# Rotation partners by ScalarE copies, a split start of the FFN output, and a last norm kept token-major

### What does this kernel compute?

```python
def rope_2d(x):                       # on q and k of the latent tokens only
    def rot(t, p):
        ang = (p[:, None] * inv_freq[None, :]).reshape(bshape)
        cos, sin = jnp.cos(ang), jnp.sin(ang)
        t1, t2 = t[..., :quarter], t[..., quarter:]
        return jnp.concatenate([t1 * cos - t2 * sin, t2 * cos + t1 * sin], axis=-1)
    return jnp.concatenate([rot(x[..., :half], row), rot(x[..., half:], col)], axis=-1)

def swiglu(h, w_in, w_out):
    a, g = jnp.split(h @ w_in, 2, axis=-1)
    return (jax.nn.silu(a) * g) @ w_out

def second_block(x, ...):
    for l in range(DEPTH):
        ...
        x = layer_norm(alpha * x + 0.5 * swiglu_2(x, w_ff2_in[l], w_ff2_out[l]), ln3_g[l], ln3_b[l])
    return x
```

### Which lines change?

The permutation products are gone. Within each query and key tile ScalarE copies the latent half of the two PSUM banks with the partition halves exchanged, VectorE multiplies by cosine and by sine (the table now carries the sign) and adds into `QK`. Some of the modulation work (`RET_QKV_ADA`, transfers of 512 KB and two VectorE passes each) moves from the query and key tiles to the value tiles. `ffn_out` begins with the output blocks 4 to 7 of its first two weight tiles, whose banks are free earlier, and then does blocks 0 to 3. The last layer norm applies gain and bias token-major with rows loaded beforehand and stores three pieces; it has no transposes, no split for a next layer and no dummy weight splits.

```diff
-        RET_QKV_ADA = [0, 2, 1, 2, 1, 2, 1, 2, 1, 1, 1, 1, 1, 0, 0, 0]
+        RET_QKV_ADA = [0, 2, 1, 1, 1, 1, 1, 1, 2, 2, 2, 1, 1, 0, 0, 0]
...
-            sp.wait_ge(block_ready, DC * (NORMS + 1))
-            sp.dma_start(out, X[:, :, LAT]).then_inc(out_done, 16)
+            for n, (tb, some) in enumerate(OUT_PARTS):   # (0, all), (1, first 512), (1, last 512)
+                sp.wait_ge(y_ready, n + 1)
+                sp.dma_start(out[:, tb, some], y_tok[:, tb, some]).then_inc(out_done, 16)
...  ffn_out
-                pe.wait_ge(sums_taken, group(phase, 0, 2))
+                pe.wait_ge(sums_taken, group(phase, 0, 0))
+                for t in range(2):
+                    wait_tile(s0 + t, 0)
+                    part(t, range(4, DC))
+                pe.wait_ge(sums_taken, group(phase, 0, 2))
+                for t in range(2):
+                    part(t, range(4)).then_inc(tile_used, 1)
+                pe.wait_ge(operand_ready, ready)
...  TensorE, beside value tiles 0 to 3
-                    rotated(2 * u)
-                    rotated(2 * u + 1)
...  ScalarE, each query and key tile, ahead of its weight split
+                act.wait_ge(tile_used, s + 1 + SPLIT)
+                b = pair("ret_qkv", u)
+                for to, own in (HALVES, HALVES[::-1]):
+                    ins = nc.scalar.copy(partner_r[to, u % 2], ps[own, b:b + 2, T:TT])
+                ins.then_inc(rot_ready, 1)
...  VectorE, each query and key tile
-                copy(QK[:, bass.ds(i * 8 + 2 * u, 2), :], ps[:, b:b + 2, :]).then_inc(sums_taken, 1)
+                if u == 0:
+                    dve.wait_ge(tables_in, 16)
+                dve.wait_ge(rot_ready, u + 1)
+                other = partner_r[:, u % 2]
+                dve.drain()
+                copy(QK[:, 2 * u:2 * u + 2, CTX], ps[:, b:b + 2, CTX])
+                tt(rtmp[:], ps[:, b:b + 2, LAT], rope_r[:, 0], ALU.mult)
+                tt(other, other, rope_r[:, 1], ALU.mult)
+                dve.drain()
+                tt(QK[:, 2 * u:2 * u + 2, LAT], rtmp[:], other, ALU.add).then_inc(sums_taken, 1)
...  VectorE, last layer norm
+                if final:
+                    stt(y_tok[:, 0], x_tok[:, 0], negmu[:, 0:1], last_rows[:, 0], ALU.add, ALU.mult)
...
+                if final:
+                    dve.wait_ge(rstd_ready, n * 2 + 1)
+                    stt(y_tok[:, 0], y_tok[:, 0], inv_std[:, 0:1], last_rows[:, 1], ALU.mult, ALU.add).then_inc(y_ready, 1)
+                    stt(y_tok[:, 1], x_tok[:, 1], negmu[:, 1:2], last_rows[:, 0], ALU.add, ALU.mult)
+                    dve.drain()
+                    dve.wait_ge(rstd_ready, n * 2 + 2)
+                    for tb, some in OUT_PARTS[1:]:
+                        stt(y_tok[:, tb, some], y_tok[:, tb, some], inv_std[:, 1:2], last_rows[:, 1, some], ALU.mult, ALU.add
+                            ).then_inc(y_ready, 1)
+                    return
```

More of the change, by code:

```diff
@@ L134, in build @@
     expd = at("expd", [P, 2, 4, T], AR + 48)
-    rtmp = at("rtmp", [P, 2, 2, T], AR + 84)
+    rtmp = at("rtmp", [P, 2, T], AR + 84)
+    partner_r = at("partner_r", [P, 2, 2, T], AR + 86)
     att = at("att", [P, 2, 6, T], AR + 84)
@@ L154, in build @@
     unused = at("unused", [P, D], 99, mybir.dt.bfloat16)
+    last_rows = at("last_rows", [P, 2, D], AR + 64)
+    y_tok = at("y_tok", [P, 2, D], AR + 72)
     QK1 = at("QK1", [P, 12, TT], AR)
@@ L240, in build @@
             "lgam_linear", "lgam_curve", "decays_exp", "decays_ready", "lgam_ready"))
-        (rot_ready, rot_taken, att_ready, att_decayed, ho_ready, ho_var, ho_std, ho_normed, ho_turned, ho_copied,
+        (rot_ready, att_ready, att_decayed, ho_ready, ho_var, ho_std, ho_normed, ho_turned, ho_copied,
          ada_taken) = map(sem, (
-            "rot_ready", "rot_taken", "att_ready", "att_decayed", "ho_ready", "ho_var", "ho_std", "ho_normed",
+            "rot_ready", "att_ready", "att_decayed", "ho_ready", "ho_var", "ho_std", "ho_normed",
             "ho_turned", "ho_copied", "ada_taken"))
@@ L275, in build @@
         x_even = sem("x_even")
+        y_ready = sem("y_ready")
         low_ready, halves_added = sem("low_ready"), sem("halves_added")
@@ L308, in build @@
         HO_BANK = [0, 1, 3] * 4 + [4, 5, 6, 4]
+        OUT_PARTS = [(0, slice(0, D)), (1, slice(0, 512)), (1, slice(512, D))]
         def score_bank(r):
@@ L352, in _ @@
                                  ).then_inc(raw_full[u], 16)
-            sp.wait_ge(block_ready, DC * (NORMS + 1))
-            sp.dma_start(out, X[:, :, LAT]).then_inc(out_done, 16)
-            sp.wait_ge(out_done, 16)
+            for n, (tb, some) in enumerate(OUT_PARTS):
+                sp.wait_ge(y_ready, n + 1)
+                sp.dma_start(out[:, tb, some], y_tok[:, tb, some]).then_inc(out_done, 16)
+            sp.wait_ge(out_done, 16 * len(OUT_PARTS))
         @block.gpsimd
@@ L396, in _ @@
                 pool.wait_ge(rows_in, layer * 32 + 32)
+            pool.wait_ge(sums_taken, group("ff2_in", LAYERS2 - 1, 5) + 2)
+            pool.dma_start(last_rows[:], lnrow[bass.ds(2 * LAYERS2, 1)].rearrange("a p k c -> (a p) k c")
+                           ).then_inc(rows_in, 16)
         @block.tensor
@@ L506, in deep, with ffn_out, part, body @@
                 tiles(phase, layer, pe, body, per=4 * parts)
-            def ffn_out(phase, cols, number, after=None):
+            def ffn_out(phase, cols, ready, after=None):
                 width = cols.stop - cols.start
-                pe.wait_ge(sums_taken, group(phase, 0, 2))
[L513 to L522, removed]
+                s0 = PH[phase][0]
+                def part(t, blocks):
+                    for ci in range(2):
+                        for m in blocks:
+                            ins = product(ps[:, m, 0:width], ci * DC + m, s0 + t, hid_hi[:, 2 * t + ci, cols],
+                                          hid_lo[:, 2 * t + ci, cols], t == 0 and ci == 0, False)
+                    return ins
+                pe.wait_ge(sums_taken, group(phase, 0, 0))
+                for t in range(2):
+                    wait_tile(s0 + t, 0)
+                    part(t, range(4, DC))
+                pe.wait_ge(sums_taken, group(phase, 0, 2))
+                for t in range(2):
+                    part(t, range(4)).then_inc(tile_used, 1)
+                pe.wait_ge(operand_ready, ready)
+                def body(i, u, s, turn):
+                    wait_tile(s, turn)
+                    for ci in range(2):
+                        blk = bass.ds(i * 8 + 2 * (u + 2) + ci, 1)
+                        for m in range(DC):
+                            ins = product(ps[:, m, 0:width], ci * DC + m, s, hid_hi[:, blk, cols], hid_lo[:, blk, cols],
+                                          False, False)
+                    ins.then_inc(tile_used, 1)
                 def last(i, u, s, turn):
@@ L532, in last @@
                             after(m - 3)
-                tiles(phase, 0, pe, body(0), 0, 1)
-                tiles(phase, 0, pe, body(1), 1, 8)
-                tiles(phase, 0, pe, body(9), 9, 1)
+                tiles(phase, 0, pe, body, 2, 8)
                 tiles(phase, 0, pe, last, 10, 1)
@@ L650, in _ @@
             wide("ret_qkv", 0, h_hi, h_lo, TT, 4, 4)
[L652 to L659, removed]
             def ret_scores(h, part):
@@ L664, in ret_scores @@
                 elif part == 0:
-                    pe.wait_ge(rot_taken, 8)
+                    pe.wait_ge(sums_taken, group("ret_qkv", 0, 8) + 2)
                 for kb in range(3 * part, 3 * part + 3):
@@ L675, in beside_value @@
             def beside_value(u):
-                if u < 4:
-                    rotated(2 * u)
-                    rotated(2 * u + 1)
-                elif u == 5:
+                if u == 5:
                     ret_scores(0, 0)
@@ L717, in _ @@
             wide("ffn_in0", 0, h_hi, h_lo, TT, 4)
-            pe.wait_ge(operand_ready, 4)
-            ffn_out("ffn_out0", slice(0, TT), 0, lambda c: squares(2, slice(0, TT), [c], SQ, 0))
+            ffn_out("ffn_out0", slice(0, TT), 4, lambda c: squares(2, slice(0, TT), [c], SQ, 0))
             squares(2, slice(0, TT), range(5, DC), SQ, 0)
@@ L942, in _ @@
             wide_both("ffn_in1", 0, h_both[:, :, :, LAT], 2)
-            pe.wait_ge(operand_ready, 8)
-            ffn_out("ffn_out1", slice(0, T), 1)
+            ffn_out("ffn_out1", slice(0, T), 8)
             for layer in range(LAYERS2):
@@ L1247, in _ @@
                 ff_out("ff2_out", "ff2_in", layer, layer * 7 + 15)
-                turned_norm(layer * 3 + 2)
+                if layer < LAYERS2 - 1:
+                    turned_norm(layer * 3 + 2)
         @block.scalar
@@ L1313, in split_halves, with layer_norm @@
                     next_hi(0, PH[phase][0] + PH[phase][2] - 2 + SPLIT, layer * (NL // 4), half)
-            def layer_norm(n, phase, layer, j):
+            def layer_norm(n, phase, layer, j, final=False):
```

(36 more changed lines are left out.)

### Where does the old version spend its time?

The page is one execution under the profiler, slowest core; times in us unless marked ns, Lnnn a source line. Parts: engine busy times, 40 slices in busy tenths (PEclk is TensorE's granted clock), DMA queues, the critical chain, the costliest instruction groups (busy, mean ns, idle before and its releaser), DMA issues.

```text
span 3073.6 us, 45052 instructions
## 1 busy us (share of the span) xinstructions
PE 2937.6 (96%) x17768; PEld 2517.2 (82%) x17768; DVE 2003.2 (65%) x2725; ACT 1263.0 (41%) x1450; POOL 24.1 (1%) x33
## 2 busy tenths in 40 slices
PE   8999999999989889999999898999999999999998
PEld 5896887887867678988889787888888898887886
DVE  5755656675657667477557767775677477677765
ACT  5212224222144455344443533654544344425554
POOL 0000000000000000010000000000100000000000
PEclk9999999999999989999999999999999999999999
DMA  7420343444521135455545323555555543234554
GB/s 286 170 91 27 130 151 130 171 165 156 176 76 69 55 137 190 163 193 191 205 165 178 116 92 137 186 187 192 180 189 190 207 163 138 97 138 157 185 191 151
DMA packets 72058, 474.30 MB, mean 154 GB/s; under 512 B 8016, under 2 KB 9200, under 8 KB 20336
## 3 DMA queue, kind: packets, MB, share of 16 engines
q1 hardware_dynamic: 58352, 418.47, 37.8%
q10 hardware_dynamic: 11520, 41.95, 4.2%
q0 software_dynamic: 2048, 11.92, 1.0%
HBM read 471.26 MB, written 1.05 MB: 154 GB/s over the span
## 4 chain that ended last, share of the span: by engine, by line
PE 86%; DVE 7%; ACT 3%; DVEq 2%; issue 1%; DMA 0%; ACTq 0%; SPq 0%
PE ps L462 18%; PE ps L409 11%; PE ps L410 11%; PE ps L411 11%; PE ps L463 9%; PE ps L415 6%; PE ps L416 6%; PE ps L417 6%; DVE w_lo L1762 2%; PE ps L702 1%; ACT w_hi L1259 1%; DVE w_lo L1816 1%; PE ps L669 1%; PE ps L789 1%; PE ps L808 0%
## 5 line engine op out<-in xcount | busy, mean ns | idle before, releaser
L1762 DVE TENSOR_TENSOR w_lo<-raw,w_hi 128x2048 fp32r<-128x2048 f32 x371 | 850.5, 2292 | 529.5 <-ACT w_hi L1259 528.1
L1259 ACT CAST w_hi<-raw 128x2048 fp32r<-128x2048 f32 x369 | 703.9, 1908 | 788.6 <-PE ps L411 435.6
L462 PE MATMUL ps<-l_both,w_hi 128*128 128x512 f32 x2048 | 721.2, 397 | 8.3 <-DVE l_both L2360 4.1
L463 PE MATMUL ps<-l_both,w_lo 128*128 128x256 f32 x2048 | 573.7, 280 | 0.0
L462 PEld LDWEIGHTS ps<-l_both,w_hi 128*128 128x128 f32 x2048 | 387.1, 189 | 101.4 <-issue 9.6
L463 PEld LDWEIGHTS ps<-l_both,w_lo 128*128 128x128 f32 x2048 | 389.0, 190 | 0.0
L409 PE MATMUL ps<-h_both,w_hi 128*128 128x512 f32 (+1 forms) x736 | 286.8, 390 | 16.9 <-DVE h_both L1823 12.3
L410 PE MATMUL ps<-h_both,w_hi 128*128 128x512 f32 (+1 forms) x736 | 282.2, 383 | 0.0
L411 PE MATMUL ps<-h_both,w_lo 128*128 128x512 f32 (+1 forms) x736 | 281.9, 383 | 0.0
L409 PE MATMUL ps<-l_both,w_hi 128*128 128x256 f32 x848 | 250.2, 295 | 7.9 <-DVE ba L2424 2.9
L410 PE MATMUL ps<-l_both,w_hi 128*128 128x256 f32 x848 | 241.8, 285 | 0.0
(11 more groups left out here) (466 smaller groups left out, 5047.8 us busy)
## 6 DMA issues: line engine op xcount, KB each, us to landing
raw<-in_ws SPq DMA_DIRECT2D x396, 1024.0 KB, 4.8
aT<-in_aw ACTq DMA_DIRECT2D x80, 512.0 KB, 3.5
ln_rows<-in_lnrow POOLq DMA_DIRECT2D x4, 1024.0 KB, 7.0
X<-in_xt SPq DMA_DIRECT2D x1, 2048.0 KB, 17.2
dist<-in_ret_dist POOLq DMA_DIRECT2D x1, 2048.0 KB, 14.1
relB<-in_relb POOLq DMA_DIRECT2D x2, 768.0 KB, 5.6
c_rows<-in_crow POOLq DMA_DIRECT2D x1, 1024.0 KB, 8.4
out<-X SPq DMA_DIRECT2D x1, 1024.0 KB, 4.8
```

The source lines that it names most:

```text
L462: mm(o.rearrange("p (a b) -> p a b", b=T), w_hi[:, s % SPLIT, blk], rhs[:, :, c, :], start=c == 0, stop=False)
L463: ins = mm(o[:, 0:T], w_lo[:, raw_slot(s), blk], rhs[:, 0, c, :], start=False, stop=c == DC - 1)
L1259: nc.scalar.copy(w_hi[:, s % SPLIT], raw[:, raw_slot(s)]).then_inc(hi_done, 1)
L1762: tt(w_lo[:, raw_slot(s)], raw[:, raw_slot(s)], w_hi[:, s % SPLIT].bitcast(F32), ALU.subtract).then_inc(lo_done, 1)
```

### How long did it take before?

| what | value |
|---|---|
| measured time | 3080.16 us |
| profiled execution: its own time, span | 3075.36 us, 3073.6 us |
| TensorE busy | 2937.6 us (96%) |
| VectorE busy | 2003.2 us (65%) |
| ScalarE busy | 1263.0 us (41%) |
| chain that ended last | TensorE 86%, VectorE 7%, ScalarE 3% |
| 60 to 148 us (query and key tiles): VectorE, ScalarE busy | 63.75, 24.47 of 88 us |
| one query/key tile: VectorE copy from PSUM, 128x1024 | 1.23 us |
| weight split on VectorE, on ScalarE | 2.29 us, 1.91 us |
| output transfer, issue to landing | 4.8 us |

### What did the forecast say?

TensorE was taken to bound the kernel at all three places but the end, where the chain after its last product counts. Gains of 6.9 + 10.5 + 6 = 23, less 1.5 for small new waits, gave 3058.5 us, range 3051 to 3066.

### What happened to the run time?

Run time went down by 1.0%.

The kernel after takes 3047.72 us (median of four, 3047.61 to 3051.2) against 3080.07 us: a ratio of 0.9896, 95% interval 0.9879 to 0.9914, or 32.4 us less. I had predicted 3058.5 us with a range from 3051 to 3066. The profiled execution of after took 3047.77 us, span 3046.0 us; that of before 3075.36 and 3073.6. So the two traces are 27.6 us apart, and 4.7 us of the measured gain (3080.07 less 3075.36) is that the profiled execution of before was a quick one.

A forecast was written before the change was run, and what follows sets the result against it.

The forecast's parts named there:

- FFN output: At its two starts, waiting 13.9 us: all but about 0.3 of 7.7 filled, 3 of 6.2; together about 10.5 us gained.
- Rotation: Query, key and value tiles: permutation products beside value tiles go, 1.7 us a tile, 6.9 us over four tiles.
- The rival that I had named: Query and key tiles: VectorE hands over eight some 4 us late, TensorE stalls over 30 us, about 3090 us; slower 0.03.
- small new waits: An allowance of 1.5 us taken off the summed gain; for the rotation, at most 1 us at the first tile.
- The end: After the last product: 16.3 us to the end of the span become 10 us, a gain of 6.

### Why the prediction had the right mechanism and too small a gain

- **The main cause.** The kernel went from 3080.07 to 3047.72 us, 32.4 us less; the traces, 27.6 us apart, show where. The split start of the FFN output gave most: 14.1 us between the two traces (9.58 and 4.49), 12.7 us with that part alone. The partners copied by ScalarE gave 7.0 us, the short end 6.55 us.
- **Rotation: right, 6.9 us predicted, 7.0 in the trace.** The permutation products took 1.7 us beside each of four value tiles and went. The three more VectorE passes and the wait for ScalarE's two copies (0.58 us each) fit inside tiles of 10.9 us; TensorE got no new wait between 55 and 300 us. The rival that I had named, that VectorE hands over eight tiles too late and so stalls TensorE for over 30 us, did not occur: in a tile in which VectorE also makes the decay factors, its weight split was done 2.2 us before TensorE needed it. The 1.5 us that I took off the sum for small new waits were not needed.
- **FFN output: the step that failed, a term that was mis-sized.** I priced the two waits ahead of the FFN output by their idle time alone, "together about 10.5 us", and put the slower products behind them at nothing; the stretches gave 14.1. The idle itself I had right: 7.7 and 6.25 us went down to none and 3.6, 10.3 us less. What I left out is what the granted clock does behind a wait. In the kernel before, it fell to half while TensorE stood still for 7.7 us and was at 0.50 until 744 us, though products ran again from 741.3: the first eight took 3.5 us. With spare products put into the two waits, and nothing else changed, the clock stayed at 1.0, those eight took 1.95 us, and the two stretches gained 1.6 and 1.3 us. The Trainium skill says the same of the engine in "TensorE: Matmul & The Clock Gate", section "What's actually happening": "the default state is throttled, and activity releases the throttle". The trace agrees: 0.50 is the 1.2 GHz level and 1.0 the 2.4 GHz level, and it was activity in the wait that held the clock. The second start shows that not every wait costs this: the two waits of 1.9 and 1.6 us that the change leaves there had the clock at 1.00 all through, against 0.73 and 0.85 in the two windows of 8 us around the single wait of 6.25 us.
- **The end: right, 6 us predicted, 6.55 in the trace.** The chain behind the last product shrank from 16.3 to 9.8 us, as the transposes, gain and bias passes, the next split and half of the last store's time went. With this part alone it was 6.6 us.
- **The remaining 4.7 us are not in the traces.** Traces 27.6 us apart stand against medians 32.4 us apart, and in a second measurement of the whole change 29.8 us, since the kernel before varies: 3070.7 to 3086.3 us over 34 executions in three sessions (medians 3080.07, 3074.73, 3079.04), and its profiled one took 3075.36. I took a gain read from a quick execution off the median of others. It matters: with 27.6 us off 3080.07 the kernel would have taken 3052.5 us, inside my range of 3051 to 3066, and it took this difference to leave it. Part of the spread goes with the granted clock. Of the 30 executions of before that have their mean clock on record, the seven at 0.979 or less took 3077.3 to 3086.3 us, the six at 0.983 or more 3070.7 to 3076.3; those of after had 0.987 to 0.989. Why the clock differs between executions of one kernel, and why those of after lie closer together, stays open; the slower executions of before have no trace.

In sum: 21.6 us were predicted, 27.6 lie between the traces. The 6.0 us are 3.6 for the FFN starts, of which the spare products show 2.9 to be the clock, 1.5 for waits that did not come, 0.6 in the rotation, the end and the untouched stretches together, and 0.3 lost in rounding the predicted sum (6.9, 10.5 and 6 make 23.4, less 1.5).

### What carries over to other kernels?

A wait of TensorE can cost more than the row of the wait says, here 1.3 us more for one of 6.25 us and 1.6 for one of 7.7: look at the granted clock in the windows behind it and add what the products lose there. Work that can run on banks already free, as blocks 4 to 7 did here, takes back both. Take a predicted gain off the execution that its rows come from, not off the median of others. And when stages that the change does not touch move by several us between two traces, compare stretch by stretch and do not read the whole difference as the effect.

### What did the runs show of the hardware that was not expected?

The FFN input stages of the second block run at one of two steady rates, and which one differs from stage to stage and from one execution to the next. Two such stages of the same trace, the kernel before, 1940 to 2100 us and then 2820 to 2980 us, both at a granted clock of 1.00 (busy us, mean ns of one | idle before):

```profile
L462 PE MATMUL ps<-l_both,w_hi 128*128 128x512 f32 x446 | 154.7, 391 | 0.0
L463 PE MATMUL ps<-l_both,w_lo 128*128 128x256 f32 x446 | 124.9, 280 | 0.0
```

```profile
L462 PE MATMUL ps<-l_both,w_hi 128*128 128x512 f32 x425 | 150.3, 399 | 0.0
L463 PE MATMUL ps<-l_both,w_lo 128*128 128x256 f32 x425 | 119.4, 281 | 0.0
```

The windows also hold a few products of the stage before, so it is the mean that tells: 391 against 399 ns for a 512-column product, no idle time ahead of it in either. The weight splits come every 5.55 us in the one and every 5.65 in the other, 2% apart, which over the 32 tiles of a stage is some 3.4 us. Of the four such stages the trace of before has one at the longer period, that of after three, the repeat of after two, in code that the change leaves alone; the first of the four had the shorter period in all eight traces. By these periods the second block of after lost some 7 us (two stages) against before, and yet it came out only 1.0 us slower; part of what made up for it is the clock, which in one stretch of before (1900 to 1940 us) was granted 0.87 on the mean, and 0.96 at the same place of after (1875 to 1913 us). What sets the rate was not tried.

The other thing is what a product behind a wait costs: 32 spare products put behind the wait of 7.7 us lengthened the stretch by 7.4 us, their time at full rate (32 x 0.227 = 7.3), and the clock came back as it had before (0.50 from 740 to 744 us and 0.87 from 744 to 748, against 0.50 and 0.91). The stretch at half clock did not grow with the work behind it.
